# Hybrid decoder layer: the two halo rows of attention with their weights standing in TensorE

## The edit

For a halo unit the kernel before holds the values of a head (128 columns, a high and a low part of 64 each) as TensorE's weights and moves 4 columns of attention weights, high and low of two rows: 16 multiplications for 8 heads and 2 blocks of keys. The kernel after holds 32 columns of attention weights and moves the values of four heads, 512 columns: 4 multiplications, all into one bank. The attention weights of the four heads that are not moved are zeros in those columns, set once by GpSimd. Of the 32 x 512 sums, only those that pair a row with its own head are used. VectorE adds them up in `halo_sum` over the groups, and after the last group TensorE transposes them once (8 transposes) and VectorE copies and adds the two rows into `o_acc`. This is a step later than before, so the first pair of heads is joined a step later (`finish_at`). Apart from that, the split of the last query block in high and low parts moves from step 3 to step 4 of the list.

```diff
--- before.py
+++ after.py
@@ -126,7 +126,7 @@
     for v, u in enumerate(closing):
         if u > last_unit[n_sub - 2]:
             add_step[u + 3 - last_unit[n_sub - 2] - 1] = v
-    halo_step = max(j for j, v in add_step.items() if units[closing[v]][1] is None)
+    halo_step = max(j for j, v in add_step.items() if units[closing[v]][1] is None) + 1
 
     finish_at = {max(j, halo_step) + 1: units[closing[v]][1] for j, v in add_step.items() if units[closing[v]][1] is not None}
     finish_at = {j: p for j, p in finish_at.items() if j + 1 < len(tail)}
@@ -166,6 +166,9 @@
         previous.append(bank_of.get(bank))
         bank_of[bank] = len(banks)
         banks.append(bank)
+
+    half_heads = heads // 2
+    halo_cols, half_cols = 2 * heads * HALO, half_heads * HALO
 
     stack = ExitStack()
     n = Names(nc, stack)
@@ -207,8 +210,10 @@
             stick = [m.sb(f"stick{i}", [P, 2, SUB + 1]) for i in range(2)]
             weight = [m.sb(f"weight{i}", [P, 2, SUB]) for i in range(2)]
             wT = [m.sb(f"wT{i}", [P, 2 * blocks, 2, SUB], F32R) for i in range(2)]
-            haloT = m.sb("haloT", [P, blocks, heads, 2, HALO], F32R)
+            haloT = m.sb("haloT", [P, blocks, 2 * (halo_cols + half_cols)], F32R)
             o_acc = m.sb("o_acc", [P, heads, own])
+
+            halo_sum = m.sb("halo_sum", [halo_cols, BANK])
             with ExitStack() as proj:
                 w_ = Names(nc, proj)
                 wv_hi, wv_lo = w_.sb("wv_hi", [P, kc, d_attn], F32R), w_.sb("wv_lo", [P, kc, d_attn], F32R)
@@ -280,6 +285,7 @@
         v_hi_done, v_done = n.sem("v_hi_done"), n.sem("v_done")
         qst_done, q_hi_done, q_done, hq_clear, hq_done = (n.sem(x) for x in ("qst_done", "q_hi_done", "q_done", "hq_clear", "hq_done"))
         cleared = n.sem("cleared")
+        halo_added, halo_turned = n.sem("halo_added"), n.sem("halo_turned")
         (z_done, z_low, z_sum, rest_done, scanned, edge_done, mul_done, weight_done, turned, hi_done, lo_done, values_done, half_added, o_added) = (
             n.sem(x) for x in ("z_done", "z_low", "z_sum", "rest_done", "scanned", "edge_done", "mul_done", "weight_done", "turned",
                                "hi_done", "lo_done", "values_done", "half_added", "o_added"))
@@ -419,6 +425,11 @@
         def up_bank(j):
             return (t_all, o_all, pj_all)[j % 3]
 
+        def halo_part(part):
+
+            first = part * heads * HALO
+            return haloT.rearrange("p b (i c) -> p b i c", i=2)[:, :, :, first:first + half_cols]
+
         def rows_of(e):
             return slice(e * HEAD_DIM, (e + 1) * HEAD_DIM)
 
@@ -466,7 +477,7 @@
 
         def queries_at(i):
 
-            return {1: [2], 3: [3]}.get(i, [])
+            return {1: [2], 4: [3]}.get(i, [])
 
         def wo_at(s, j):
             if s != n_sub:
@@ -684,7 +695,9 @@
                     if p is None:
                         if g >= 2:
                             act.wait_ge(values_done, halo_values[g - 2] + 1)
-                        act.activation(haloT[:, :, :, 0, :], wT_ps[u % 2][:, 0:blocks * 2 * heads].rearrange("p (b h j) -> p b h j", b=blocks, j=HALO),
+                        else:
+                            act.wait_ge(cleared, 1)
+                        act.activation(halo_part(0), wT_ps[u % 2][:, 0:blocks * 2 * heads].rearrange("p (b i c) -> p b i c", b=blocks, i=2),
                                        ACT.Copy).then_inc(hi_done, 1)
                         return
                     i = pair_count[value_of(u)]
@@ -1020,8 +1033,8 @@
                     g, p, t, w = units[u]
                     dve.wait_ge(hi_done, u + 1)
                     if p is None:
-                        dve.tensor_tensor(haloT[:, :, :, 1, :], wT_ps[u % 2][:, 0:blocks * 2 * heads].rearrange("p (b h j) -> p b h j", b=blocks, j=HALO),
-                                          as_f32(haloT[:, :, :, 0, :]), ALU.subtract).then_inc(lo_done, 1)
+                        dve.tensor_tensor(halo_part(1), wT_ps[u % 2][:, 0:blocks * 2 * heads].rearrange("p (b i c) -> p b i c", b=blocks, i=2),
+                                          as_f32(halo_part(0)), ALU.subtract).then_inc(lo_done, 1)
                         return
                     dst = wT[pair_count[value_of(u)] % 2].rearrange("p (e b) s q -> p e b s q", e=2)
                     nb, at = w // P, slice(t * P, (t + 1) * P)
@@ -1034,11 +1047,11 @@
                     if g > 0:
                         dve.wait_ge(o_added, v)
                     if p is None:
-                        dve.wait_ge(cleared, 1)
-                        o = o_ps[v % 2][:, 0:heads * 2 * HALO].rearrange("p (h s j) -> p h s j", h=heads, s=2)
-                        dve.tensor_tensor(o_acc[:, :, 0:HALO], o_acc[:, :, 0:HALO], o[:, :, 0, :], ALU.add).then_inc(half_added, 1)
-                        dve.wait_ge(half_added, g + 1)
-                        dve.tensor_tensor(o_acc[:, :, 0:HALO], o_acc[:, :, 0:HALO], o[:, :, 1, :], ALU.add).then_inc(o_added, 1)
+                        part = o_ps[v % 2][0:halo_cols, :]
+                        if g == 1:
+                            dve.tensor_copy(halo_sum[:, :], part).then_inc(o_added, 1)
+                        else:
+                            dve.tensor_tensor(halo_sum[:, :], halo_sum[:, :], part, ALU.add).then_inc(halo_added if g == n_sub - 1 else o_added, 1)
                         return
                     acc = o_acc[:, 2 * p:2 * p + 2, HALO:]
                     o = o_ps[v % 2].rearrange("p (e q) -> p e q", e=2)
@@ -1046,6 +1059,15 @@
                         dve.tensor_copy(acc, o).then_inc(o_added, 1)
                     else:
                         dve.tensor_tensor(acc, acc, o, ALU.add).then_inc(o_added, 1)
+
+                def finish_halo():
+
+                    bank = o_ps[halo_values[-1] % 2]
+                    o = bank[:, 0:heads * (halo_cols + HALO)].rearrange("p (h c) -> p h c", h=heads)
+                    dve.wait_ge(halo_turned, 1)
+                    dve.tensor_copy(o_acc[:, :, 0:HALO], o[:, :, 0:HALO]).then_inc(half_added, 1)
+                    dve.wait_ge(half_added, 2)
+                    dve.tensor_tensor(o_acc[:, :, 0:HALO], o_acc[:, :, 0:HALO], o[:, :, heads * HALO:(heads + 1) * HALO], ALU.add).then_inc(o_added, 1)
 
                 def mean(j):
 
@@ -1179,6 +1201,8 @@
                         low_queries(b)
                         if b == n_q - 1:
                             halo_queries()
+                    if value_at.get(i - 4) == halo_values[-1]:
+                        finish_halo()
                     if i - 3 in value_at:
                         add_output(value_at[i - 3])
                     if roots_at(s, j):
@@ -1381,7 +1405,7 @@
                         low_x(kc - 1)
                     if i == kc // 2:
 
-                        pool.memset(o_acc[:, :, 0:HALO], 0.0).then_inc(cleared, 1)
+                        pool.memset(as_f32(haloT[:, :, :]), 0.0).then_inc(cleared, 1)
                     if s < n_sub - 1:
                         for part in x_splits(s, j):
                             low_x(part)
@@ -1599,10 +1623,11 @@
                     if v >= 2:
                         pe.wait_ge(o_added, v - 1)
                     if p is None:
-                        for h in range(heads):
+                        for i in range(2):
                             for b in range(blocks):
-                                m = pe.matmul(o_ps[v % 2][:, h * 2 * HALO:(h + 1) * 2 * HALO], v_both[g % 2][:, b, h, :, :], haloT[:, b, h, :, :],
-                                              start=(b == 0), stop=(b == blocks - 1))
+                                m = pe.matmul(o_ps[v % 2][0:halo_cols, :], haloT[:, b, i * halo_cols:(i + 1) * halo_cols],
+                                              v_both[g % 2][:, b, i * half_heads:(i + 1) * half_heads, :, :].rearrange("p h s e -> p (h s e)"),
+                                              start=(i == 0 and b == 0), stop=(i == 1 and b == blocks - 1))
                         m.then_inc(values_done, 1)
                         return
                     slot = wT[pair_count[v] % 2]
@@ -1614,6 +1639,15 @@
                                               slot[:, e * blocks + b, part, first:], start=(b == 0 and part == 0), stop=(b == blocks - 1 and part == 1))
                     m.then_inc(values_done, 1)
 
+                def turn_halo():
+
+                    pe.wait_ge(halo_added, 1)
+                    for h in range(heads):
+                        first = (h % half_heads) * 2 * HEAD_DIM
+                        m = pe.transpose(o_ps[halo_values[-1] % 2][:, h * halo_cols:(h + 1) * halo_cols], halo_sum[:, first:first + 2 * HEAD_DIM],
+                                         ident[0:halo_cols, 0:halo_cols])
+                    m.then_inc(halo_turned, 1)
+
                 for part in range(len(value_parts[0])):
                     values_of(0, part)
                 first_keys()
@@ -1628,6 +1662,8 @@
```

(2 more changed lines are left out.)

## What the kernel has to compute

```python
def stick_breaking_attention(q, k, v):
    # A[t,s] = sigmoid(z_ts) * prod_{s<j<t} (1 - sigmoid(z_tj)), s < t
    def block(args):
        i, qi = args
        z = jnp.einsum('bhqd,bhkd->bhqk', qi, kf) * scale
        q_pos = i * Q_BLOCK + jnp.arange(Q_BLOCK)
        causal = key_pos[None, :] < q_pos[:, None]
        log_1m_beta = jnp.where(causal, jax.nn.log_sigmoid(-z), 0.0)
        stick = lax.cumsum(log_1m_beta, axis=3, reverse=True) - log_1m_beta
        a = jnp.where(causal, jnp.exp(jax.nn.log_sigmoid(z) + stick), 0.0)
        return jnp.einsum('bhqk,bhkd->bhqd', a, vf)
...
def reference(x, ...):
    for l in range(DEPTH):
        h = rmsnorm(x, norm_mix_pre[l])
        proj = h @ w_in[l]                     # pool input, q, k, v
        pool_out = multiscale_pool(u_pool, w_pool[l])
        attn_out = stick_breaking_attention(heads(q), heads(k), heads(v))
        merged = jnp.concatenate([rms_normalize(pool_out) * pool_scale[l],
                                  rms_normalize(attn_out) * attn_scale[l]], axis=-1)
        x = x + rmsnorm(merged @ w_out[l], norm_mix_post[l])
        h = rmsnorm(x, norm_ffn_pre[l])
        up = causal_depthwise_conv(h @ w_up[l], conv_w[l], conv_b[l])   # width 3
        gate, val = up[..., :D_FF], up[..., D_FF:]
        x = x + rmsnorm((jax.nn.silu(gate) * val) @ w_down[l], norm_ffn_post[l])
```

## Where the time went without the edit

| | before |
|---|---|
| median of 3 runs | 611.47 us (611.18 to 614.44) |
| profiled execution | 610.94 us |
| span of its slowest core | 609.1 us |
| TensorE matmuls busy | 559.5 us (92%), 3900 |
| TensorE weight loads busy | 522.9 us (86%), 3900 |
| VectorE busy | 451.3 us (74%) |
| ScalarE busy | 369.1 us (61%) |
| GpSimd busy | 227.1 us (37%) |
| cores of that execution | 600.1 to 609.1 us, granted clock 0.971 to 0.984 |

### One profiled run, no edit

How to read it: one execution, slowest core, us unless ns; L and a number is a source line. 1 busy time by engine, 2 the same in 40 slices (tenths; PEclk the granted TensorE clock), 3 DMA queues, 4 the chain that set the end, 5 groups by cost and what they waited for, 6 DMA issues and landing times.

```text
span 609.1 us, 10775 instructions; the slowest of 8 cores (600.1 to 609.1 us)
## 1 busy us (share of the span) xinstructions
PE 559.5 (92%) x3900; PEld 522.9 (86%) x3900; DVE 451.3 (74%) x730; ACT 369.1 (61%) x685; POOL 227.1 (37%) x334
## 2 busy tenths in 40 slices
PE   4999699999999999999979798768799999999996
PEld 3888698999989999898978687667799999988885
DVE  3578777777877787776888998899888877773444
ACT  5687577556774676844555666544767656663343
POOL 3005524454253443633326744561245334240000
PEclk9999799999999999999999989969799999999999
DMA  8952331003210132110151112826775655553611
GB/s 223 282 169 68 105 104 53 19 18 121 70 53 19 34 106 70 56 53 0 54 151 60 49 41 86 271 76 171 247 209 179 192 180 175 189 190 104 201 41 69
DMA packets 30323, 69.43 MB, mean 114 GB/s; under 512 B 2752, under 2 KB 13248, under 8 KB 30272
## 3 DMA queue, kind: packets, MB, share of 16 engines
q1 hardware_dynamic: 30272, 68.76, 36.4%
HBM read 67.70 MB, written 1.05 MB: 113 GB/s over the span
## 4 chain that ended last, share of the span: by engine, by line
PE 31%; DVE 12%; ACT 3%; issue 2%; DMA 2%; POOL 1%; DVEq 0%; SPq 0%; ACTq 0%; POOLq 0%
PE pj_ps L1724 5%; PE z_ps L1724 5%; PE pj_ps L1443 3%; PE pj_ps L1445 2%; PE pj_ps L1444 2%; PE o_ps L1443 2%; PE o_ps L1445 2%; PE o_ps L1444 2%; PE wT_ps L1443 2%; PE wT_ps L1445 2%; PE wT_ps L1444 2%; DVE stick L1015 1%; DVE wo_lo L1079 1%; DMA wu_f<-in_w_u 1%; DVE mix L1230 1%
## 5 line engine op out<-in xcount | busy, mean ns | idle before, releaser
L1339 POOL TENSOR_TENSOR weight<-beta,stick 128x512 f32<-128x512 f32 (+2 forms) x71 | 75.2, 1058 | 169.3 <-issue 108.6
L1015 DVE TENSOR_TENSOR_SCAN stick<-z_ps,carry,beta 128x256 f32<-128x256 f32 (+1 forms) x128 | 86.7, 718 | 5.2 <-ACT z_ps L679 4.1
L1443 PE MATMUL pj_ps<-x_hi,wk_hi 128*128 128x256 f32 x224 | 66.2, 296 | 4.4 <-DVE v_both L957 4.4
L1444 PE MATMUL pj_ps<-x_lo,wk_hi 128*128 128x256 f32 x224 | 64.4, 287 | 0.0
L1445 PE MATMUL pj_ps<-x_hi,wk_lo 128*128 128x256 f32 x224 | 64.4, 287 | 0.0
L1427 POOL TENSOR_TENSOR f_f<-conv,conv 128x256 f32<-128x256 f32 x22 | 31.3, 1424 | 87.8 <-ACT conv L890 59.4
L1443 PE MATMUL pj_ps<-wv_hi,x_hi 128*128 128x512 f32 x128 | 52.3, 409 | 8.3 <-DVE wv_lo L913 8.3
L693 ACT ACTIVATE wT<-wT_ps 128x512 fp32r<-128x512 f32 (+1 forms) x64 | 37.4, 585 | 35.5 <-PE wT_ps L1591 34.6
L1028 DVE TENSOR_TENSOR wT<-wT_ps,wT 128x512 fp32r<-128x512 f32 (+1 forms) x64 | 42.9, 670 | 13.9 <-ACT wT L693 12.8
L1322 POOL TENSOR_TENSOR x_lo<-x_f,x_hi 128x512 fp32r<-128x512 f32 (+2 forms) x30 | 35.7, 1189 | 40.8 <-ACT x_hi L615 40.8
L1445 PE MATMUL pj_ps<-wv_hi,x_lo 128*128 128x512 f32 x128 | 50.7, 396 | 0.0
(11 more groups left out here) (300 smaller groups left out, 1876.0 us busy)
## 6 DMA issues: line engine op xcount, KB each, us to landing
up_f<-in_w_up SPq DMA_DIRECT2D x32, 512.0 KB, 4.1
xn<-in_x_rows SPq DMA_DIRECT2D x14, 512.0 KB, 3.4
x_f<-in_xT SPq DMA_DIRECT2D x24, 256.0 KB, 2.5
mix<-in_w_up SPq DMA_DIRECT2D x12, 512.0 KB, 4.6
up_f<-in_w_down SPq DMA_DIRECT2D x12, 512.0 KB, 3.6
wo_f<-in_w_out SPq DMA_DIRECT2D x16, 256.0 KB, 2.7
mix<-in_w_down SPq DMA_DIRECT2D x8, 512.0 KB, 3.5
w_st<-in_w_v SPq DMA_DIRECT2D x8, 256.0 KB, 7.6
```

The source lines that it names most:

```text
L1015: last = dve.tensor_tensor_scan(stick[u % 2][rows, e, SUB - w:SUB][:, ::-1], rest[:, ::-1], beta[u % 2][rows, e, 0:w], start, ALU.mult, AL ...
L1339: pool.tensor_tensor(unit_view(weight[u % 2], u, 0, w), unit_view(beta[u % 2], u, 0, w), unit_view(stick[u % 2], u, SUB - w + 1, w), ALU.m ...
L1443: pe.matmul(bank, w_hi, m_hi, start=first, stop=False)
L1444: pe.matmul(bank, w_hi, m_lo, start=False, stop=False)
```

## A guess before measuring

The prediction took TensorE as the limit in groups one to six and VectorE as what the last group waits for: 611.5 - 5.6 + 0.65 + 0.5 = 607.0 us, with a range of 604.8 to 609.8.

## On the chip

Run time went down by 1.3%.

The kernel after takes 604.5 us (603.12 to 605.22), the kernel before, timed beside it, 611.97 us: a ratio of 0.9869, with a 95% interval of 0.9834 to 0.9903, or about 7.5 us less. The prediction had 607.0 us with 604.8 as its lower end.

The account below looks back on a forecast made before the run.

Parts of the forecast that it names:

- Moving the rounding by one step, still ahead of its first use, I take as nothing: Last query block's high/low split on VectorE, moved one step later: claimed to change the time by nothing.
- 0.94 us a group, over six groups 5.6 us: Halo products on TensorE, groups one to six: 1.86 us of work replaced by 0.92 us, all saved on the path.
- room in all of the first six groups: VectorE in groups one to six: claimed to have room for 0.34 us more addition work a group.
- TensorE as the limit in all six groups: Groups one to six: TensorE busy 39.88 of 40.00 us between 143 and 183 us, so its saved work shortens the kernel.
- 0.65 us of VectorE's work and 0.5 us of crowding in the last group: Last group: VectorE's additions cost 0.34 plus 0.31 us; the first pair's later join adds up to 0.5 us.
- The way to a slower kernel: Last group stalls on the TensorE round trip and later join, losing about 4.5 us twice: about 615 us; slower, chance 0.05.

## Looking back

### Why the prediction had the direction and missed the size

The main cause of the measured gain is the one the prediction set to nothing. Moving the rounding of the last query block (its split in a high and a low part on VectorE) one step later, alone, gave a ratio of 0.9917 (0.9888 to 0.9945), about 5.1 of the 7.5 us (in its trace 4.0 us, all of them in the stretch right behind it); the halo change alone gave 0.9956 (0.9931 to 0.998), about 2.7 us; together the kernel has 0.9869.

- **"Moving the rounding by one step, still ahead of its first use, I take as nothing": wrong, and the step that failed.** The prediction asked when the rounding's result is needed, and not what stands behind it in VectorE's order. Behind it stood the read of two banks of projected values, which TensorE needed for the first key projection. In the trace of the kernel before TensorE waited 4.4 us there on every core; with the rounding moved, 0.6 to 1.4 us. With the rounding put directly behind that read, and ahead of everything else of its step, the gain was the same within the intervals (ratio 0.993), so it is the read that counts.
- **The clock was not in the sum.** After those 4.4 us of standing still TensorE's multiplications followed each other at 0.22 instead of 0.12 us, its lower level of 1.2 GHz instead of 2.4, and 24 of them took up to 5.1 instead of 2.85 us. With 34 useless multiplications put into the wait, the projection started as late as before but kept the full clock, and the next seven units of attention (from the end of the fourth unit's scan to the end of the eleventh's) took 33.6 instead of 35.8 us. So of the 4.6 us by which this stage became shorter, 2.2 are the clock, and the other 2.4, by difference, come from the shorter wait. The Trainium skill, TensorE: Matmul & The Clock Gate, section "What's actually happening", says that a monitor sets the clock by how busy the engine has been lately; the trace agrees, with the granted clock at 0.75 from 72 to 80 us, behind the wait, and at 1.00 in that stretch with the wait filled.
- **Part of it was given back.** The wait fell by about 3.8 us and the 24 multiplications by about 2.2 us, together 6.0, but the stage of seven units only by 4.6 us in the median, from 35.8 to 31.2 us, and not at all on one core, with 34.9 us before and 35.1 us after. On that core ScalarE waited 8.7 us for token rows that come in a chain of load, squares, load, against 4.4 us before. With four of these loads left out the stage took 30.4 to 30.9 us on all cores, so at best 5.3 of the 6.0 us are seen; the kernel's time, 601.9 and 602.4 us, showed no gain that the comparison could resolve.
- **"0.94 us a group, over six groups 5.6 us": right mechanism, wrong size.** The halo change alone shortened the stretch of these groups (219.7 us from the first halo unit's scan to the last scan of the sixth group) by 3.9 us. TensorE's time for a group's halo products fell from 1.79 to 1.01 us, 0.78 us and not 0.94: the prediction set the span of the weight loads, 1.86 us, against the distance of long multiplications, 4 x 0.23 us. And only five groups paid, 5 x 0.78 = 3.9 us: from one halo unit's scan to the next each of the five intervals was 0.8 to 0.9 us shorter, and from the sixth one's scan to the end of its group it took 33.7 us against 33.6 before. In the sixth, near 300 us, the freed time became a wait. The three waits of TensorE there, on the slowest core, from 270 to 345 us before:

```profile
PE pj_ps L1443 <- DVE xo_lo L926: 1.9, 1, 1.9
...
PE o_ps L1613 <- DVE wT L1028: 1.5, 1, 1.5
PE pj_ps L1443 <- DVE wu_lo L919: 1.4, 2, 1.0
```

and from 263 to 338 us after, the same work seven microseconds earlier, on the slowest core of that execution:

```profile
PE o_ps L1638 <- DVE wT L1041: 2.5, 2, 1.6
PE pj_ps L1467 <- DVE xo_lo L939: 1.9, 1, 1.9
...
PE pj_ps L1467 <- DVE wu_lo L932: 1.7, 2, 1.4
```

  Together 4.8 us have become 6.1 us, and all three are for VectorE, which the prediction had given room in all of the first six groups. The windows of the kernel before had shown it (busy us of PE, PEld, DVE, ACT, POOL; granted clock, DMA share, GB/s), with TensorE busy for 29.25 of 34 us; the prediction had taken TensorE as the limit in all six groups from a window of an early one:

```profile
302.00:336.00 34.00, 29.25 (x221) 28.31 (x220) 27.88 (x43) 18.75 (x36) 16.91 (x25) 0.95 0.32 95
```

- **"0.65 us of VectorE's work and 0.5 us of crowding in the last group": near in sum, but for the most part not in that place.** With the halo change alone the rest of the kernel, from the last scan of the last group but one on, took 1.1 us longer, against 1.15 forecast, and the additions have the forecast lengths (0.65, 0.14 and 0.17 us). But by the medians over the cores VectorE ended its last addition into `o_acc` only 0.3 us later (52.7 instead of 52.4 us behind that scan). The other 0.8 us arose some 10 us further on, in the attention half of the output projection, where ScalarE's wait for a block of output weights by DMA was 2.6 instead of 1.5 us. Before, that wait was 1.4 to 3.5 us on single cores, and whether the halo change lengthens it was not tried. So the agreement of the sum is in good part luck.
- **The way to a slower kernel** (the round trip through TensorE stalls the last group twice, at 4.5 us each) did not come: the eight transposes waited 1.12 us for `halo_sum`, once, where TensorE has time.

By terms: forecast -5.6 + 1.15 = -4.5 us. Measured by the halo change alone -3.9 + 1.1 = -2.8 us by stages (-2.7 by the time of the kernel), and by the moved rounding alone -4.0 us by stages (-5.1 by the time of the kernel). The halo gain was forecast 1.8 us too large and the rounding's 5.1 us too small. That these two errors had opposite signs is luck, and it is why the forecast missed the gain by only 3.0 us, and the time by 2.5 us.

### What to carry to other kernels

When an instruction moves in an engine's order, look at what stood behind it, and who waits for that: its own deadline says nothing of the gain. A wait of TensorE can cost more than its length, here 2.2 us behind 4.4 us, if the clock falls behind it, so a profile's slice with a low granted clock is a place to look for such a wait first. And a saving per group was paid here only in the groups in which that engine was full: read the windows group by group, also the last but one.

### What was not expected of the hardware

- Idle time of TensorE had a price beyond itself: 4.4 us of waiting were followed by 2.2 us of slower work, and filling the wait with discarded multiplications took those 2.2 us away.
- Loading weights of 32 columns took 107 to 110 ns, where 128 columns had taken 190 to 192 ns: a quarter of the columns took over half of the time. The Trainium skill, TensorE: Matmul & The Clock Gate, section "LDWEIGHTS (loading the stationary operand)", has the time grow with the columns P, as P / 1.2 ns. The trace agrees in the difference (96 columns, 80 ns by the page, 82 ns measured) and not in the lengths: 27 and 107 ns by the page, some 80 ns less than either measured one, and here the measurement decides.
- The same four subtractions for the last query block took 3.54 us in one place of VectorE's order and 2.22 us in the other, both on core 3. In the trace of the kernel before two of them took 0.41 and 0.42 us, with little beside them on GpSimd (the end of a subtraction and one copy), and the other two 1.22 and 1.45 us, with GpSimd's product (`weight`) and then its subtraction (`x_lo`) running beside them. That these are the cause was not tried.
